# Conditioning sums of a decoder trunk's first microseconds: other loads, other engines, other fillers

### Which function is being tuned?

```python
c_act = jax.nn.silu(c)
for l in range(DEPTH):
    mod = (c_act @ w_ada[l] + b_ada[l])[:, None, :]
    shift1, scale1, gate1, shift2, scale2, gate2 = jnp.split(mod, 6, axis=-1)
    h = x * (1 + scale1) + shift1
    y = hybrid_mixer(h, ...)          # begins with z = h @ w_in
    x = layer_norm(DEEPNORM_ALPHA * x + gate1 * y, ...)
    h = x * (1 + scale2) + shift2
    f = swiglu(h, ...) if l % 2 == 0 else top2_moe(h, ...)
    x = layer_norm(DEEPNORM_ALPHA * x + gate2 * f, ...)
```

### What was edited?

- Strips 0 and 3 are loaded as four DMAs of 512 KB instead of two of 1 MB, strips 1 and 2 as two, as before; a semaphore for each part. "wa" of layer 0 comes as two DMAs. The two tiles of `x` have a semaphore each.
- All four chunks of every strip are summed by VectorE; `PE_ROWS` and the products of L1493 are gone. For the first four strips the first chunk is a plain multiplication (`tensor_scalar`) that needs no bias in the accumulator, and the last chunk of strip 3 is done in two halves of 512 columns, each with its own semaphore.
- ScalarE no longer writes the biases of vectors 0 and 1 into `ada_acc`. TensorE adds them in bank 7 by eight products with a column of the identity (12 rows by 128 columns each), as the first products of each of these two vectors. ScalarE's `ada_init(3)` moves behind its third `unit` of the mixer.
- The unread products stand inside `ada`, behind `use_bank7` and the bias products and directly in front of the last sums: five with strip 0 for vector 0, ten with strip 2 for vector 1 (there were three).
- "wa" is used in the order 0 to 7 in layer 0 too; the second half of it is waited for at the fifth chunk.

```diff
-PE_ROWS = (1, 2, 3)
-EARLY = 4
+EARLY_PARTS = (4, 2, 2, 4)
+EARLY = len(EARLY_PARTS)
...
-                if part == (1 if vec in GATES else 0) and k + 2 < L * VECS:
+                if part == (1 if vec in GATES else 0) and k + 2 < L * VECS and k != 1:
                     ada_init(k + 2)
...
-            act.wait_ge(ident_ready, 1)
-            act.wait_ge(bias_loaded, 16)
-            ada_init(0)
-            ada_init(1)
...
                 unit(2)
+                if l == 0:
+                    ada_init(3)
...
+                    col = c_act[:, 4 * kh + c:4 * kh + c + 1]
+                    if k < EARLY and kh == 0 and c == 0:
+                        link(dve.tensor_scalar(acc, w[:, c, :], col, None, ALU.mult))
                         continue
-                    ins = dve.scalar_tensor_tensor(acc, w[:, c, :], c_act[:, 4 * kh + c:4 * kh + c + 1], acc, ALU.mult, ALU.add)
-                    if c < (2 if k in PE_ROWS else 3):
+                    if k == EARLY - 1 and c == 3:
+                        dve.scalar_tensor_tensor(acc[:, 0:512], w[:, c, 0:512], col, acc[:, 0:512], ALU.mult, ALU.add).then_inc(ada_half, 1)
+                        dve.scalar_tensor_tensor(acc[:, 512:], w[:, c, 512:], col, acc[:, 512:], ALU.mult, ALU.add).then_inc(ada_summed, 1)
+                        continue
...
+            def warm_load(n, times):
+
+                wait_load(pe, ("ada", 0, n))
+                for _ in range(times):
+                    pe.matmul(ps[:, 4, :], ident[:, :], slot_of(("ada", 0, n))[:, 0:512], start=True, stop=True)
...
                 if 2 * k < EARLY:
-                    pe.wait_ge(c_ready, 1)
-                    rows = [n for n in (2 * vec, 2 * vec + 1) if n in PE_ROWS]
-                    for n in rows:
...
-                    pe.wait_ge(ada_summed, 2 * (k + 1))
+                    pe.wait_ge(bias_loaded, 16)
                     for c in range(KC):
+                        pe.matmul(ps[:, 7, c:c + 1], ada_bias[0:L * VECS, c * P:(c + 1) * P], ident[0:L * VECS, k:k + 1],
+                                  start=(c == 0), stop=False, skip_group_check=True)
+                    warm_load((0, 2)[k], (5, 10)[k])
+                    for c in range(KC):
+                        if k == 1 and c == 0:
+                            pe.wait_ge(ada_half, 1)
+                        if k == 0 and c == 0 or k == 1 and c == KC // 2:
+                            pe.wait_ge(ada_summed, 2 * (k + 1))
...
-            wait_load(pe, ("ada", 0, 2))
-            for _ in range(3):
-                pe.matmul(ps[:, 4, :], ident[:, :], slot_of(("ada", 0, 2))[:, 0:512], start=True, stop=True)
...
-                order = ((0, 4, 1, 5, 2, 6, 3, 7), range(KC))[l]
```

More of the change, by code:

```diff
@@ L279, in trunk @@
         slot_full = [sem(f"slot_full{k}") for k in range(RING)]
-        half_full = [sem(f"half_full{k}") for k in range(EARLY)]
+        part_full = [[sem(f"part_full{k}_{q}") for q in range(parts - 1)] for k, parts in enumerate(EARLY_PARTS)]
+        wa_half, ada_half = sem("wa_half"), sem("ada_half")
         ada_set, ada_summed = sem("ada_set"), sem("ada_summed")
@@ L284, in trunk @@
         unit_hi, unit_lo, unit_used = sem("unit_hi"), sem("unit_lo"), sem("unit_used")
-        prm_loaded, x_loaded, ln_loaded, rt_loaded = (sem("prm_loaded"), sem("x_loaded"), sem("ln_loaded"),
-                                                      sem("rt_loaded"))
+        prm_loaded, ln_loaded, rt_loaded = sem("prm_loaded"), sem("ln_loaded"), sem("rt_loaded")
+        x_loaded = [sem(f"x_loaded{t}") for t in range(TT)]
         const_order, consts = sem("const_order"), sem("consts")
@@ L340, in load_ada @@
             k = ADA_ORDER.index(("ada", l, n))
-            src, parts = strip_src(l, n), 2 if k < EARLY else 1
+            src, parts = strip_src(l, n), EARLY_PARTS[k] if k < EARLY else 1
             loads.append((("ada", l, n), [(q * SLOT // parts, (q + 1) * SLOT // parts, 4 // parts,
@@ L352, in trunk @@
             z0 = ZA
-            load_pe(("wa", l), [(0, KC * ZA, KC, win_src(l, 0, ZA))], (za_mm, TT * (l + 1)))
+            halves = 2 if l == 0 else 1
+            load_pe(("wa", l), [(q * KC * ZA // halves, (q + 1) * KC * ZA // halves, KC // halves,
+                                 win_src(l, 0, ZA)[:, q * KC // halves:(q + 1) * KC // halves, :]) for q in range(halves)],
+                    (za_mm, TT * (l + 1)))
             load_pe(("wb", l), [(0, SLOT, KC, win_src(l, z0, z0 + D_CONV))], (mix_used, MIX_UNITS * l + 4))
@@ L388, in trunk @@
         for n, (name, parts, _) in enumerate(loads):
-            filled[n % RING] += 16 * (1 if n < EARLY else len(parts))
+            filled[n % RING] += 16 * (1 if n < EARLY or name == ("wa", 0) else len(parts))
             place_of[name] = n % RING
@@ L392, in trunk, with part_sem @@
         L0 = len(loads)
+        def part_sem(n, name, q, parts):
+            if q < parts - 1 and n < EARLY:
+                return part_full[n][q]
+            return wa_half if name == ("wa", 0) and q == 0 else slot_full[n % RING]
         def slot_of(name):
@@ L454, in _ @@
                     sp.wait_ge(s, value)
-                for lo, hi, chunks, src in parts:
+                for q, (lo, hi, chunks, src) in enumerate(parts):
                     dst = raw[n % RING][:, lo:hi].rearrange("p (c n) -> p c n", c=chunks)
-                    sp.dma_start(dst, src).then_inc(half_full[n] if n < EARLY and lo == 0 else slot_full[n % RING], 16)
+                    sp.dma_start(dst, src).then_inc(part_sem(n, name, q, len(parts)), 16)
                 if name == ("ada", 0, 3):
                     for t in range(TT):
-                        sp.dma_start(x_sb[:, t, :], a["x"][0, t * P:(t + 1) * P, :]).then_inc(x_loaded, 16)
+                        sp.dma_start(x_sb[:, t, :], a["x"][0, t * P:(t + 1) * P, :]).then_inc(x_loaded[t], 16)
             def expert_loads(i, e, first, store):
@@ L972, in _ @@
                 ada(0, n)
+            dve.wait_ge(consts, 1)
             def residual(k, t):
@@ L1169, in hidden_lo @@
                                   ALU.subtract).then_inc(hid_lo_ready, 1)
-            dve.wait_ge(x_loaded, 16 * TT)
+            for t in range(TT):
+                dve.wait_ge(x_loaded[t], 16)
             mixer(0, lambda t: None)
@@ L1486, in ada @@
                 if 2 * k < EARLY:
-                    pe.wait_ge(c_ready, 1)
-                    rows = [n for n in (2 * vec, 2 * vec + 1) if n in PE_ROWS]
-                    for n in rows:
[L1490 to L1494, removed]
-                    pe.wait_ge(ada_summed, 2 * (k + 1))
-                    for c in range(KC):
+                    pe.wait_ge(bias_loaded, 16)
+                    for c in range(KC):
+                        pe.matmul(ps[:, 7, c:c + 1], ada_bias[0:L * VECS, c * P:(c + 1) * P], ident[0:L * VECS, k:k + 1],
[6 more added lines that the diff above has]
+                            pe.wait_ge(ada_summed, 2 * (k + 1))
                         m = pe.matmul(ps[:, 7, c:c + 1], acc[:, c * P:(c + 1) * P], ones[:, 0:1],
@@ L1527, in _ @@
             pe.wait_ge(ident_ready, 1)
-            wait_load(pe, ("ada", 0, 0))
-            for _ in range(5):
-                pe.matmul(ps[:, 4, :], ident[:, :], slot_of(("ada", 0, 0))[:, 0:512], start=True, stop=True)
             ada(0, 0)
@@ L1551, in mixer @@
                     turn_input(2, 0)
-                wait_load(pe, ("wa", l))
+                if l == 0:
+                    pe.wait_ge(wa_half, 16)
+                else:
+                    wait_load(pe, ("wa", l))
                 wa = slot_of(("wa", l))[:, 0:KC * ZA].rearrange("p (c n) -> p c n", c=KC)
-                order = ((0, 4, 1, 5, 2, 6, 3, 7), range(KC))[l]
                 for t in range(TT):
-                    for n, c in enumerate(order):
+                    for n, c in enumerate(range(KC)):
+                        if l == 0 and t == 0 and n == KC // 2:
+                            wait_load(pe, ("wa", l))
                         if l == 1 and t == 0 and n == 6:
```

25 lines of the change are left out of this document (14 added, 11 removed).

### Where does the old version spend its time?

How to read it: one execution, slowest core, us unless ns; L and a number is a source line. 1 busy time by engine, 2 the same in 40 slices (tenths; PEclk the granted TensorE clock), 3 DMA queues, 4 the chain that set the end, 5 groups by cost and what they waited for, 6 DMA issues and landing times.

```text
span 1493.0 us, 20187 instructions
## 1 busy us (share of the span) xinstructions
PE 1434.2 (96%) x7131; PEld 1173.7 (79%) x7131; DVE 1275.6 (85%) x1466; ACT 990.5 (66%) x1152; POOL 19.8 (1%) x60
## 2 busy tenths in 40 slices
PE   7999999999999999999999999999999999999994
PEld 5885899996955788788788878878878878887883
DVE  4796887776768899899899989989989989999996
ACT  2433444444333688888888788888888888887882
POOL 1000000000000000000000000000000000001000
PEclk8999999999998999999999999999999999999997
DMA  9994578876572599999999999999999999999950
GB/s 363 378 404 154 211 287 325 298 270 252 216 296 99 209 389 376 350 382 372 357 373 376 374 348 391 371 342 387 377 346 388 375 350 373 379 370 368 410 202 30
DMA packets 203457, 482.18 MB, mean 323 GB/s; under 512 B 6928, under 2 KB 31614, under 8 KB 203402
## 3 DMA queue, kind: packets, MB, share of 16 engines
q1 hardware_dynamic: 198832, 470.31, 84.0%
q0 software_dynamic: 1584, 5.77, 1.0%
q10 hardware_dynamic: 2986, 5.38, 1.0%
HBM read 475.67 MB, written 5.77 MB: 322 GB/s over the span
## 4 chain that ended last, share of the span: by engine, by line
PE 85%; DVE 7%; ACT 4%; issue 2%; DMA 0%; ACTq 0%; DVEq 0%; POOL 0%; POOLq 0%
PE ps L1544 24%; PE ps L1546 24%; PE ps L1545 24%; PE ps L1705 2%; DVE ada_acc L919 2%; ACT w_hi L807 2%; PE ps L1882 2%; PE ps L1561 2%; DVE low L1226 1%; PE ps L1662 1%; PE ps L1506 1%; PE ps L1524 1%; ACT L807 1%; PE ps L1717 0%; ACT L851 0%
## 5 line engine op out<-in xcount | busy, mean ns | idle before, releaser
L1226 DVE TENSOR_TENSOR low<-raw,w_hi 128x1024 fp32r<-128x1024 f32 x672 | 789.4, 1220 | 52.2 <-ACT w_hi L807 34.9
L807 ACT ACTIVATE w_hi<-raw 128x1024 fp32r<-128x1024 f32 x672 | 702.8, 1061 | 140.3 <-PE ps L1546 135.2
L1544 PE MATMUL ps<-w_hi,h_lo 128*128 128x512 f32 x896 | 357.5, 399 | 8.9 <-DVE low L1226 8.5
L1546 PE MATMUL ps<-w_hi,h_hi 128*128 128x512 f32 x896 | 349.9, 391 | 0.0
L1545 PE MATMUL ps<-low,h_hi 128*128 128x512 f32 x896 | 349.5, 390 | 0.0
L1544 PE MATMUL ps<-w_hi,hid_lo 128*128 128x512 f32 x536 | 210.6, 393 | 9.5 <-DVE hid_lo L1167 5.8
L1544 PEld LDWEIGHTS ps<-w_hi,h_lo 128*128 128x128 f32 x896 | 168.2, 188 | 54.7 <-DVE low L1226 20.1
L1545 PE MATMUL ps<-low,hid_hi 128*128 128x512 f32 x536 | 209.4, 391 | 0.0
L1546 PE MATMUL ps<-w_hi,hid_hi 128*128 128x512 f32 x536 | 209.2, 390 | 0.0
L1546 PEld LDWEIGHTS ps<-w_hi,h_hi 128*128 128x128 f32 x896 | 168.2, 188 | 36.3
L1545 PEld LDWEIGHTS ps<-low,h_hi 128*128 128x128 f32 x896 | 168.5, 188 | 32.8
(11 more groups left out here) (328 smaller groups left out, 1426.2 us busy)
## 6 DMA issues: line engine op xcount, KB each, us to landing
raw<-in_moe_w_gate_dram SPq DMA_DIRECT2D x56, 2048.0 KB, 7.9
raw<-in_moe_w_up_dram SPq DMA_DIRECT2D x56, 2048.0 KB, 8.5
raw<-in_moe_w_down_dram SPq DMA_DIRECT2D x56, 2048.0 KB, 8.5
raw<-in_w_ada_dram SPq DMA_DIRECT2D x20, 2048.0 KB, 8.9
raw<-in_w_in_dram SPq DMA_DIRECT2D x6, 2048.0 KB, 16.0
raw<-in_ffn_w_gate_dram SPq DMA_DIRECT2D x11, 1024.0 KB, 8.4
raw<-in_ffn_w_up_dram SPq DMA_DIRECT2D x11, 1024.0 KB, 10.6
raw<-in_ffn_w_down_dram SPq DMA_DIRECT2D x11, 1024.0 KB, 9.6
```

The costliest lines, as they stand in the source:

```text
L807: act.activation(w_hi[:, (FF_UNITS + k) % SRING, :], raw[moe_slot(m)][:, (k % 4) * UNIT:(k % 4 + 1) * UNIT], ACT.Copy).then_inc(unit_hi, 1)
L1226: dve.tensor_tensor(low[moe_slot(m)][:, part], raw[moe_slot(m)][:, part], w_hi[:, q, :].bitcast(F32), ALU.subtract).then_inc(unit_lo, 1)
L1544: pe.matmul(o, x_lo, hi, start=first, stop=False, skip_group_check=True)
L1546: return pe.matmul(o, x_hi, hi, start=False, stop=last, skip_group_check=True)
```

### What were the times without the change?

| | us |
|---|---|
| median of 3 runs | 1492.86 (1491.94 to 1493.12) |
| the profiled execution, its own time | 1494.68 |
| its span, first to last instruction | 1493.0 |
| TensorE busy in the span | 1434.2 (96%) |
| VectorE busy | 1275.6 (85%) |
| ScalarE busy | 990.5 (66%) |
| mean granted TensorE clock | 0.98 |

### What did the forecast say?

TensorE's path in the opening was taken as the bound: wait and bias +0.8 + 3.4, unread +6.0, products with `c_act` -4.5, last sums -1.5, transpositions -1.8, "wa" -0.4 give +2.0 us, median 1492.86 to 1494.9, range 1491.0 to 1497.3.

### What happened to the run time?

About level: a run takes 0.32% more time than it did.

The changed kernel took 1497.26 us (median of 7), beside 1492.5 for the kernel before (median of 7): a ratio of 1.0032, 95% interval 1.0019 to 1.0044. Run again beside more executions it took 1496.79 (12) against 1493.61 (35): 1.0022, interval 1.0011 to 1.0033. It is slower by 3 to 5 us. The forecast was +2.0 us, 1494.9, with a range to 1497.3. All executions of each kernel together have medians of 1493.4 (110) and 1496.9 (19). Executions of one kernel fall into two groups: of before, 95 of 110 take 1490.3 to 1495.6 us and 15 take 1497.4 to 1498.5; of after, 14 of 19 take 1495.6 to 1497.7 and five take 1499.7 to 1501.0; the medians of the two shorter groups (1493.2 and 1496.6) are 3.4 us apart. The profiled execution of after has a time of 1497.26 and a span of 1495.5 us, against 1494.68 and 1493.0 before.

What follows compares the result with a forecast made beforehand.

Steps and rivals of the forecast that it cites:

- Nothing up to 22 us: Opening before bank 7 opens at 22.0: vector 0 still waits for strip 1 to land, so the change gains nothing there.
- bias products: TensorE from 22.0: 16 added records at the low-clock price of 0.21 us, 3.4 us in all, ending at 25.4.
- unread ones: TensorE behind the bias products: ten unread products, 20 records, take 10.2 us for 4.22 (+6.0), ending at 35.6.
- last sums: TensorE, vector 1, behind the unread products: high clock makes them 1.96 us instead of 3.41, ending at 37.6 (-1.5).
- transpositions: TensorE behind the last sums of vector 1: high clock makes them 1.7 us instead of 3.52, ending at 39.3 (-1.8).
- "wa": TensorE's products behind the transpositions: 12.2 us instead of 12.60 (-0.4), ending at 51.5 for 49.5.
- Price and place of the fillers: Opening: ten unread products behind bank 7's wait and the bias products, 20 records costing 10.2 us, delay all queued behind.
- Carried through one to one: From the end of "wa" to the kernel's end: its shift, +2.0 us, reaches the end in full.
- The clock falls again: Rival, 25%: clock drops under last sums and transpositions before "wa", costing 1.7 to 2.3 us more; 1496.9.
- One price too high: Rival, 13%: bias products cost nothing or the clock is high from 22.0; "wa" ends at 48.1 to 48.4; 1491.6.
- The sums decide: Rival, 5%: VectorE's sums at 28.5, not the fillers, set the opening; "wa" ends at 43.4, -6.1 us, 1486.8.
- Smaller loads: Rival, 2%: smaller DMAs slow the load queue, strip 0 taking 5.3 us more and delaying strip 1; 1500.2.

### Why was the prediction right in its steps and short in its size?

**The opening: right, term by term.** Nothing up to 22 us (bank 7 opened at 21.9, forecast 22.0); bias products 3.57 (3.4); unread ones 10.23 (10.2); last sums 1.68 (1.96); transpositions 1.81 (1.7); "wa" 12.03 (12.2). The end of "wa" is +1.73 for the forecast +2.0; the second traces of both kernels give 51.58 - 49.19 = +2.39. Price and place of the fillers, the choice that carried the sum, were confirmed by taking seven away. That 10.23 met 10.2 so closely is partly luck: the same ten took 10.38 in the second trace and 11.60 in the one with two loads a strip, above the 10.9 that the prediction had as the upper value. That VectorE's speed, the halves, the smaller loads and the order of "wa" would cost and save nothing under the fillers fits the traces: VectorE stood 9.3 us, "wa" ran without a wait, and the median with two loads a strip could not be told from that of after. The halves and the order of "wa" were not run by themselves. One small reading was off without a cost: the half sums ended at 29.2, not near 28.5 or before 29, since VectorE waited 0.2 and 0.6 us for the loads of strip 2.

**Carried through one to one: right on the whole, not in a single trace.** Taking the seven products out moved "wa" by 5.9 and the median by 6.1; leaving out the last three as well moved them by +2.10 and +2.15. Over the thirteen traces "wa" ends anywhere from 44.7 to 54.2 us, and from there to the end of the span ten take 1442.7 to 1444.3 us; the others, both with three in front and two behind and the one with two loads a strip, take 1445.2 to 1446.7. So behind the opening a low stretch more or less adds or takes 0.5 to 1.3 us between the traces of before and after, and up to some 3 us in others: the pair of profiled executions differs by 2.58 us in time, the second pair (1494.37 and 1496.29) by 1.92.

**The step that was short** is "the median 1492.86 becomes 1494.9": it put the difference of two profiled executions onto a median. By the traces of both pairs it would be +1.9 to +2.6; the medians say +3.2 (second comparison) to +4.8 (first; its seven executions of before all lie at 1493.1 or less, and two of its seven of after at 1500.4 or more). The two traced executions of before lie 1.0 to 1.3 above its median of 1493.4, those of after 0.6 below to 0.4 above its own. So the trace of before seems to have a costlier course of the clock than most of its executions: low under the products with `c_act`, last sums and transpositions, as the earlier trace rows show, and I read that price as before's usual one and booked a gain of 3.3 us for the last two (1.5 and 1.8) against it. The mean granted clock that is on record for single executions bears out the first half: both traced executions of before had 0.980, and of the 103 executions of before with a clock on record only 22 were at that or lower, while the 34 at 0.982 have a median of 1493.2; those of after, 0.983 and 0.984, lie in the middle of its 19. That the difference lies in the opening, and that it is the missing 1 to 2 us, is argued, not shown: both traces of before show the same course, and an execution at its median was not traced. It stays open. That 1497.26 came out 0.04 us inside the upper bound of 1497.3 is luck: the sum was 2.4 us short of it.

**The rivals.** *The clock falls again* did not come in either trace of after; it came with the fillers in front of the wait and cost the 1.6 us by which the transpositions were longer (3.42 for 1.81), a little under the 1.7 to 2.3 worked out. *One price too high*: no, though the bias products do cost 1.87 where the clock is high. *The sums decide*: only without the ten. *Smaller loads*: no slower queue; the last sums behind strip 1 started at 18.33, not after 19, and transfers ran at 405 to 415 GB/s. The estimate of 4 us more, worked out from the fit in the Trainium skill, "DMA: Bandwidth & Descriptors" (Anatomy of one DMA — SWDGE (gpsimd) path), didn't come; the page gives that fit for DMAs that GpSimd issues, while SP issues these, and the measurement decides.

**The chances** gave 0.62 to within 0.2%. Measured were +0.22% and +0.32%: at the edge and above it. With a sum of +2.0, bounds of +0.5 to +2.9 and a median that can sit 1 us off its own trace, slower deserved about as much as the same.

The Trainium skill, "TensorE: Matmul & The Clock Gate" (Part 1), says that the watch behind the clock runs free of the kernel's start. The two traces of after fit this, though two can't show it: the clock of the opening rose between 28.0 and 28.5 us in the one and between 28.5 and 29.0 in the other (whose vector 0 was only 0.2 us later), and one ran at 0.50 between 1469 and 1472 us, the other at 0.95.

### What carries over to other kernels?

Filler products that hold the clock are ordinary work on an ordered queue: they are free only up to the moment at which what they wait for is ready, and beyond it each one moves the end by its whole duration. So count them against that moment: here, with VectorE done near 29 us, three in front and two behind ended 0.3 us past it (29.17), three behind the bias products 1.1 (29.84) and ten 6.5 (35.71), while none at all cost 2 us net against three, through the low clock. When the forecast is about as large as the spread of one kernel's executions, compare the profiled execution with the median first, and its mean granted clock with that of the other executions where it is on record, and add that distance to the range on both sides.

### What did the runs show that I had not expected?

- A busy TensorE isn't a fast one: under last sums and transpositions it was busy for all of the 6 us from 28 to 34 with the clock at 0.50 (the kernel with a chunk by TensorE), and for 10.12 of 13 us at 0.50 in the kernel without fillers.
- As the forecast had taken without a row of it, a bias product with weights of 12 rows costs 3.57 / 16 = 0.22 us a record at the low clock and 1.87 / 16 = 0.12 at the high one, the price of 128 rows.
- The plain multiplication of a 128x1024 chunk took 752 ns on VectorE, less than the 0.81 us that the forecast took from another line, where multiply-and-add with a second tensor took 1284.
